# Hybrid attention, mLSTM and SwiGLU layer on one core: the first weight block taken by k into four banks, the conv columns copied later, the last 256 output columns summed apart

**Profiler page.** The page is one execution under the profiler, slowest core; times in us unless marked ns, Lnnn a source line. Parts: engine busy times, 40 slices in busy tenths (PEclk is TensorE's granted clock), DMA queues, the critical chain, the costliest instruction groups (busy, mean ns, idle before and its releaser), DMA issues.

```text
span 390.9 us, 5336 instructions
## 1 busy us (share of the span) xinstructions
PE 381.5 (98%) x2101; PEld 327.5 (84%) x2101; DVE 241.3 (62%) x312; ACT 199.1 (51%) x246; POOL 36.0 (9%) x46
## 2 busy tenths in 40 slices
PE   7999999999999999999999999999999999999993
PEld 6999998777788888888878888888888888888882
DVE  3868868648529576569548683745738366473224
ACT  5862997554675546063447463552726437163014
POOL 3996000000000010000110000000000000000002
PEclk9999999999999999999999999999999999999997
DMA  7997176944535589626335757548184472920002
GB/s 260 274 288 260 36 239 225 329 143 124 191 115 174 166 311 324 210 91 202 139 107 199 239 177 246 177 147 297 58 289 146 176 252 76 316 107 0 0 0 108
DMA packets 48697, 70.55 MB, mean 180 GB/s; under 512 B 2300, under 2 KB 33064, under 8 KB 48680
## 3 DMA queue, kind: packets, MB, share of 16 engines
q1 hardware_dynamic: 48520, 70.05, 53.9%
q10 hardware_dynamic: 160, 0.27, 0.2%
HBM read 69.26 MB, written 1.05 MB: 180 GB/s over the span
## 4 chain that ended last, share of the span: by engine, by line
PE 87%; DVE 6%; DMA 3%; ACT 1%; issue 1%; POOL 0%; SPq 0%; POOLq 0%; ACTq 0%
PE pa L1102 19%; PE pp L1111 14%; PE pp L1112 14%; PE pp L1113 14%; PE pa L1104 10%; DVE w_lo L718 2%; PE pa L1112 2%; PE pa L1111 2%; PE pa L1113 2%; DVE region_a L739 2%; DMA w_raw<-in_w_in 2%; PE pp L1082 1%; DMA x_sb<-in_x 1%; PE pp L1084 1%; PE pp L1083 1%; PE pa L1390 1%
## 5 line engine op out<-in xcount | busy, mean ns | idle before, releaser
L718 DVE TENSOR_TENSOR w_lo<-w_raw,w_hi 128x2048 fp32r<-128x2048 f32 x38 | 86.4, 2285 | 36.6 <-ACT w_hi L433 36.4
L433 ACT ACTIVATE w_hi<-w_raw 128x2048 fp32r<-128x2048 f32 x38 | 72.7, 1917 | 26.0 <-PE pp L1113 14.8
L1102 PE MATMUL pa<-hT,w_hi 128*128 128x512 f32 x320 | 79.9, 392 | 0.0
L1102 PEld LDWEIGHTS pa<-hT,w_hi 128*128 128x128 f32 x320 | 58.2, 189 | 10.8
L1038 DVE TENSOR_TENSOR w_lo<-w_raw,w_hi 128x2048 fp32r<-128x2048 f32 x24 | 53.6, 2287 | 8.9 <-ACT w_hi L684 8.9
L1111 PE MATMUL pp<-w_hi,hT 128*128 128x512 f32 x128 | 51.2, 400 | 0.0
L1113 PE MATMUL pp<-w_lo,hT 128*128 128x512 f32 x128 | 49.9, 390 | 0.0
L1112 PE MATMUL pp<-w_hi,hT 128*128 128x512 f32 x128 | 49.9, 390 | 0.0
L1104 PEld LDWEIGHTS pa<-hT,w_lo 128*128 128x128 f32 x320 | 43.7, 190 | 3.1
L1104 PE MATMUL pa<-hT,w_lo 128*128 128x256 f32 x320 | 44.6, 282 | 0.0
L684 ACT ACTIVATE w_hi<-w_raw 128x2048 fp32r<-128x2048 f32 x24 | 44.0, 1899 | 0.0
(11 more groups left out here) (218 smaller groups left out, 526.7 us busy)
## 6 DMA issues: line engine op xcount, KB each, us to landing
w_raw<-in_w_in SPq DMA_DIRECT2D x21, 1024.0 KB, 5.2
w_raw<-in_w_ffn_gate SPq DMA_DIRECT2D x11, 1024.0 KB, 5.4
w_raw<-in_w_ffn_up SPq DMA_DIRECT2D x11, 1024.0 KB, 6.3
w_raw<-in_w_ffn_down SPq DMA_DIRECT2D x11, 1024.0 KB, 6.6
w_raw<-in_w_o SPq DMA_DIRECT2D x4, 1024.0 KB, 5.6
w_raw<-in_w_out_attn SPq DMA_DIRECT2D x2, 1024.0 KB, 5.0
w_raw<-in_w_out_mlstm SPq DMA_DIRECT2D x2, 1024.0 KB, 5.1
x_sb<-in_x SPq DMA_DIRECT2D x4, 256.0 KB, 3.5
```

What stands on the lines that cost most here:

```text
L433: nc.scalar.activation(w_hi[:, slot_of(c), :], w_raw[:, c % RAW, :], ACT.Copy).then_inc(hi_ready, 1)
L718: nc.vector.tensor_tensor(w_lo[:, slot_of(c), :], w_raw[:, c % RAW, :], w_hi[:, slot_of(c), :].bitcast(F32), ALU.subtract).then_inc(lo_rea ...
L1102: mm(banks[:, f, :], w_hi[:, s, w[k]], hT[:, k], start=(k == 0), stop=False)
```

**Starting point.**

| | before |
|---|---|
| time, median of 3 runs | 394.87 us (393.46 to 395.36) |
| profiled execution, its own time | 392.98 us |
| its span | 390.9 us |
| granted TensorE clock, mean | 0.995 |
| PE busy | 381.5 us, 98% of the span |
| DVE, ACT, POOL busy | 241.3, 199.1, 36.0 us |
| x tile 1, last half: issued, read by DVE | 2.18 us, 6.21 us |
| norm of half 1 on DVE, tile 0 (L859 at 6.83 us) | 0.48 us |
| first gate matmul (L1145) starts | 22.11 us |
| first matmul of chunk 2 (L1082) starts | 24.00 us |
| last matmul (L1113): start, length | 383.79 us, 0.39 us |
| last store's issue on ACT's queue (L703) | 387.83 us |

**Computes.**

```python
def rms_norm(x, g):
    y = x * lax.rsqrt(jnp.mean(x * x, axis=-1, keepdims=True) + 1e-6)
    return y * g

def causal_depthwise_conv(x, w):          # four taps along the tokens
    xp = jnp.pad(x, ((0, 0), (3, 0), (0, 0)))
    y = xp[:, 0:s] * w[0]
    for j in range(1, 4):
        y = y + xp[:, j:j + s] * w[j]
    return y

h = rms_norm(x, mix_norm_g)
proj = h @ w_in
(q_a, k_a, v_a, q_m, k_m, v_m, o_m, i_m, f_m, g_a, g_m) = jnp.split(proj, split_points, axis=-1)
y_a = attention(q_a, k_a, v_a)            # 8 heads, causal, ALiBi slopes
q_m, k_m = jnp.split(silu(causal_depthwise_conv(concat(q_m, k_m), conv_qk)), 2, axis=-1)
log_i = i_m + b_igate
log_f = log_sigmoid(f_m + b_fgate)
y_m = head_layer_norm(mlstm(q_m, k_m, v_m, log_i, log_f) * sigmoid(o_m), mlstm_norm_g)
merged = sigmoid(g_a) * (y_a @ w_out_attn) + sigmoid(g_m) * (y_m @ w_out_mlstm)
x = x + merged @ w_o
h = rms_norm(x, ffn_norm_g)
x = x + (silu(h @ w_ffn_gate) * (h @ w_ffn_up)) @ w_ffn_down
return rms_norm(x, final_norm_g)
```

**Modification.** Chunks 0 and 1 hold no longer 256 feature columns each with all eight k, but all 512 columns of the first block with k 0 to 3 and k 4 to 7; PE sums four feature tiles in the four banks of pp, and chunks 2 and 3 go to pa. x is loaded in two DMAs and chunk 0 in two; the conv rows and the norm gain are loaded on ACT's queue. ACT norms half 1 of x and DVE half 0; the last four transposes of x (tile 1, half 1) come behind the hi products of chunk 0. DVE makes the lo part of chunk 0's first half, which GpSimd made, and GpSimd starts its masks when the fourth hT_lo is set. The copy of the conv columns comes behind the lo part of chunk 2, conv 0 and 1 are made one after the other behind the lo part of chunk 5, and the log of the forget gate is moved up. At the end the columns 768 to 1023 of tile 1 get their last product in a bank of their own and are added and squared apart (DVE), GpSimd makes one gain product and only the power of each norm, and the sums of the squares are added on DVE. Below is the core of the diff.

```diff
-        xT = [pa[:, 0, 0:S], pp[:, 1, 0:S], pp[:, 2, 0:S], pp[:, 3, 0:S],
...
+        xT = [pa[:, k % 4, k // 4 * S:(k // 4 + 1) * S] for k in range(KT)]
...
@@ -268,7 +271,7 @@
             if c < C_OUT:
                 b, h = divmod(c, 2)
-                if b < FEATURE_MAJOR:
+                if 0 < b < FEATURE_MAJOR:
...
@@ -290,27 +293,21 @@
...
+                    sp.wait_ge(first_half_lo, 1)
                 if c == 0:
-                    for n, loaded in enumerate((*piece_loaded, chunk_loaded[0])):
...
+                    sp.dma_start(as_source(w_raw[:, 0, 0:CH // 2], src), src[:, 0:2]).then_inc(first_half_loaded, 16)
+                    sp.dma_start(as_source(w_raw[:, 0, CH // 2:CH], src), src[:, 2:4]).then_inc(chunk_loaded[0], 16)
...
-            for t in range(T):
-                for h in range(2):
-                    sp.dma_start(x_t[:, t, HALVES[h]], x_d[:, t, HALVES[h]]).then_inc(x_loaded[t][h], 16)
+            sp.dma_start(x_t[:, 0], x_d[:, 0]).then_inc(x_loaded[0], 16)
+            sp.dma_start(x_t[:, 1], x_d[:, 1]).then_inc(x_loaded[1], 16)
             for c in range(C_FFN + 2):
                 load(c, chunk_source(c))
-                if c == 0:
-                    sp.dma_start(vec_rows[0:4, :], mlstm_norm_g.rearrange("a (h p) -> (a h) p", p=P)).then_inc(vec_loaded, 16)
-                    sp.dma_start(vec_rows[4:36, :], conv_qk.rearrange("a j (f p) -> (a j f) p", p=P)).then_inc(vec_loaded, 16)
+                if c == 1:
...
@@ -379,11 +376,7 @@
...
-            for n in range(2):
-                part = slice(PIECES[n], PIECES[n + 1])
-                pool.wait_ge(piece_hi[n], 1)
-                nc.gpsimd.tensor_tensor(w_lo[:, 0, part], w_raw[:, 0, part], w_hi[:, 0, part].bitcast(F32),
-                                        ALU.subtract).then_inc(piece_lo, 1)
+            pool.wait_ge(hT_lo_set, 4)
...
                 rsqrt(n)
+            def out_gain(t, h):
+                pool.wait_ge(x3_done[2 * t + h], 1)
+                nc.gpsimd.tensor_tensor(rb_t[:, t, HALVES[h]], x_t[:, t, HALVES[h]], gain_fin[:, HALVES[h]], ALU.mult
+                                        ).then_inc(gained[2 * t + h], 1)
+            def out_rsqrt(t):
+                pool.wait_ge(x3_meansq_set[t], 1)
+                nc.gpsimd.tensor_tensor(rstd[:, 4 + t:5 + t], meansq[:, 4 + t:5 + t], minus_half[:, 0:1],
+                                        ALU.pow).then_inc(rstd_done, 1)
+            pool.wait_ge(gain_fin_loaded, 16)
+            out_gain(0, 1)
+            out_rsqrt(0)
+            out_rsqrt(1)
...
+            def tap3(n):
+                act.wait_ge(chunk_used, max(n + 1, 2))
+                if n == 0:
...
+                for ft in (2 * n, 2 * n + 1):
                     col = 4 + 3 * 8 + ft
...
-            norm_half0(0)
-            act.wait_ge(piece_loaded[0], 16)
-            nc.scalar.activation(w_hi[:, 0, 0:512], w_raw[:, 0, 0:512], ACT.Copy).then_inc(piece_hi[0], 1)
-            norm_half0(1)
+            norm_half1(0)
+            act.wait_ge(first_half_loaded, 16)
+            nc.scalar.activation(w_hi[:, 0, 0:512], w_raw[:, 0, 0:512], ACT.Copy).then_inc(row_hi[0], 1)
             act.wait_ge(gcol_set, 1)
             for k in range(4):
                 xT_hi(k)
             act.wait_ge(chunk_loaded[0], 16)
             nc.scalar.activation(w_hi[:, 0, CH // 2:CH], w_raw[:, 0, CH // 2:CH], ACT.Copy).then_inc(hi_ready, 1)
+            norm_half1(1)
+            split_hi(1)
             for k in range(4, KT):
                 xT_hi(k)
-            for c in range(1, AHEAD):
...
+                if c == 3:
+                    tap3(3)
                 split_hi(c + AHEAD)
...
-                if c < 4:
-                    tap3(c)
-                elif c < 8:
+                if c == 1:
+                    tap3(0)
+                    tap3(1)
+                    act.wait_ge(gate_rows_set, 1)
+                    nc.scalar.activation(row_l, row_l, ACT.Exp).then_inc(exp1_done, 1)
+                    act.wait_ge(exp1_done, 1)
+                    nc.scalar.activation(row_l, row_l, ACT.Ln, bias=1.0).then_inc(log_done, 1)
+                elif c == 2:
+                    tap3(2)
+                elif c in (4, 5, 6, 7):
                     copy_qk(c)
...
+            def out_square(n, ready, cols):
+                act.wait_ge(ready, 1)
+                if n:
+                    act.wait_ge(x3_squares, n)
+                nc.scalar.activation(o_sb[:, 0:cols.stop - cols.start], x_t[:, n // 2, cols], ACT.Square, scale=D ** -0.5,
+                                     accum_out=sumsq[:, 8 + n:9 + n]).then_inc(x3_squares, 1)
+            def out_scale(t, h, ready):
+                act.wait_ge(gained[2 * t + h], 1)
+                act.wait_ge(rstd_done, 5 + t)
+                nc.scalar.activation(rb_t[:, t, HALVES[h]], rb_t[:, t, HALVES[h]], ACT.Copy, scale=rstd[:, 4 + t:5 + t]
+                                     ).then_inc(ready, 1)
+            out_square(0, x3_done[0], HALVES[0])
+            out_square(1, x3_done[1], HALVES[1])
+            out_square(2, x3_done[2], HALVES[0])
+            out_square(3, x3_part_done, QUARTERS[2])
+            out_scale(0, 0, out00_ready)
+            out_scale(0, 1, out01_ready)
+            out_scale(1, 0, out10_ready)
+            act.wait_ge(out10_ready, 1)
+            act.dma_start(out_d[:, 1, HALVES[0]], rb_t[:, 1, HALVES[0]]).then_inc(stored, 16)
...
@@ -845,34 +863,38 @@
...
             for t in range(T):
-                dve.wait_ge(x_loaded[t][1], 16)
                 if t:
+                    dve.wait_ge(gain_turned, 1)
+                    nc.vector.tensor_copy(gcol[:, :], pa[:, 3, 0:KT]).then_inc(gcol_set, 1)
                     dve.wait_ge(square_dve, 1)
+                dve.wait_ge(x_loaded[t], 16)
...
-                nc.vector.tensor_scalar(rb_t[:, t, HALVES[1]], x_t[:, t, HALVES[1]], rstd[:, t:t + 1], None,
-                                        ALU.mult).then_inc(half1_normed, 1)
-            dve.wait_ge(piece_loaded[1], 16)
-            nc.vector.tensor_copy(w_hi[:, 0, 512:1024], w_raw[:, 0, 512:1024]).then_inc(piece_hi[1], 1)
+                nc.vector.tensor_scalar(rb_t[:, t, HALVES[0]], x_t[:, t, HALVES[0]], rstd[:, t:t + 1], None,
+                                        ALU.mult).then_inc(half0_normed, 1)
+            dve.wait_ge(first_half_loaded, 16)
+            nc.vector.tensor_copy(w_hi[:, 0, 512:1024], w_raw[:, 0, 512:1024]).then_inc(row_hi[1], 1)
             dve.wait_ge(gcol_set, 1)
-            for k in range(KT):
+            for k in range(4):
                 xT_lo(k)
+            dve.wait_ge(row_hi[0], 1)
+            dve.wait_ge(row_hi[1], 1)
+            nc.vector.tensor_tensor(w_lo[:, 0, 0:CH // 2], w_raw[:, 0, 0:CH // 2],
+                                    w_hi[:, 0, 0:CH // 2].bitcast(F32), ALU.subtract).then_inc(first_half_lo, 1)
             dve.wait_ge(hi_ready, 1)
             nc.vector.tensor_tensor(w_lo[:, 0, CH // 2:CH], w_raw[:, 0, CH // 2:CH],
                                     w_hi[:, 0, CH // 2:CH].bitcast(F32), ALU.subtract).then_inc(lo_ready, 1)
-            dve.wait_ge(vec_turned, 1)
-            nc.vector.tensor_copy(vcol[:, :], pp[:, 1, 0:36]).then_inc(vcol_set, 1)
+            for k in range(4, KT):
+                xT_lo(k)
             for c in range(1, AHEAD):
                 split_lo(c)
                 if c == 2:
+                    dve.wait_ge(vec_turned, 1)
+                    nc.vector.tensor_copy(vcol[:, :], pa[:, 3, 0:36]).then_inc(vcol_set, 1)
                     dve.wait_ge(wif_hi_set, 1)
                     nc.vector.tensor_tensor(wif[:, :, 64:100], wif_pad, wif[:, :, 0:36].bitcast(F32), ALU.subtract
                                             ).then_inc(wif_lo_set, 1)
...
+                if c == 3:
+                    conv(3)
                 split_lo(c + AHEAD)
-                if c < 4:
-                    conv(c)
+                if c == 1:
+                    conv(0)
+                    conv(1)
+                elif c == 2:
+                    conv(2)
...
@@ -1041,30 +1069,39 @@
...
+            def out_meansq(t, squares, first, rest):
+                dve.wait_ge(x3_squares, squares)
+                nc.vector.scalar_tensor_tensor(out=meansq[:, 4 + t:5 + t], in0=first, scalar=EPS, in1=rest,
+                                               op0=ALU.add, op1=ALU.add).then_inc(x3_meansq_set[t], 1)
...
+            residual(0, 0, pp[:, 0, :], ffn_out_done, 1, x3_done[0])
+            dve.wait_ge(x3_done[0], 1)
+            nc.vector.tensor_tensor(rb_t[:, 0, HALVES[0]], x_t[:, 0, HALVES[0]], gain_fin[:, HALVES[0]], ALU.mult
+                                    ).then_inc(gained[0], 1)
+            residual(0, 1, pp[:, 1, :], ffn_out_done, 2, x3_done[1])
+            residual(1, 0, pp[:, 2, :], ffn_out_done, 3, x3_done[2])
+            out_meansq(0, 2, sumsq[:, 8:9], sumsq[:, 9:10])
+            residual(1, 1, pp[:, 3, :], ffn_out_done, 4, x3_part_done)
```

(163 more changed lines are left out.)

59 lines of the change are left out of this document (14 added, 45 removed).

**Outcome.** Run time stayed within half a per cent, down by 0.42%.

| | before | changed |
|---|---|---|
| time, median | 393.77 us (393.21 to 395.36, 13 runs) | 392.22 us (391.44 to 394.02, 13 runs) |
| ratio | | 0.9958, 95% interval 0.9944 to 0.9971 |
| profiled execution, time and span | 392.98 and 390.9 us | 394.02 and 391.6 us |
| median span of the timed executions | 391.6 us | 389.8 us |
| first matmul of chunks 0, 2 and 6 in the profile | 9.98, 24.00, 48.80 us | 10.92, 25.88, 50.02 us |

The change gains 1.6 us. The two profiled executions say the reverse, 390.9 against 391.6 us: the one of before is 0.7 us under the median span of its kernel, the one of the changed kernel 1.8 us over. They can be used for stretches, not for the sum.

A forecast was written before the change was run, and what follows sets the result against it. PE, busy 98% of the span with nearly unchanged work, bounds the kernel; only first product, PE's waits and tail can give time. Net 0.3 us ahead of the tail plus 0.4 us in it: 0.7 us less, 394.2 us, range 392.8 to 395.4.

The forecast's parts named there:

- the wait of 0.6 us ahead of chunk 6: PE's wait before chunk 6 in the earlier profile, claimed to go since conv 1 is done by then.
- a loss at conv 0: DVE's conv 0 now comes late for chunk 4, claimed to cost about 0.3 us.
- chunk 2 starts about where it did: Head: despite the changed first product, stall and gates wait, chunk 2 was claimed to start about where it did before.
- A first product at 9.2 us: Head: the first matmul, at 9.98 us before, was put at 9.2 us.
- The stall of 0.4 us for the second half of chunk 0: Head: four tiles per k ask for chunk 0's second half before ACT has rounded it, about 0.4 us.
- The gates: Head: DVE's lo part of the gate columns comes later, so the gates wait about 0.6 us; before, 0.7 us slack.
- the norm that was to end 1.0 us sooner: Head: DVE's norm releasing the last transposes, 1.49 us beside GpSimd's lo part, should end 1.0 us sooner without it.
- The step on chunk 6 and conv 0: PE's 0.6 us wait ahead of chunk 6 goes, conv 0 late for chunk 4 costs about 0.3; net 0.3 us gained.
- The tail: End of kernel: shorter last addition and squares and fewer GpSimd steps save 0.9 us, 0.5 given back; net 0.4 us.
- the power on GpSimd beside DVE's gain product: Tail: GpSimd's power meets DVE's gain product as its sum met a DVE product before, giving back 0.5 us.
- The other side: GpSimd's and DVE's late work holds gates and conv 0 over 1 us each, 396 us; slower by over 0.5% had 0.06.

**Why the prediction was wrong on the size of the gain.**

The measured change is a gain of 1.6 us (392.22 against 393.77 us, ratio 0.9958, 0.9944 to 0.9971), within 0.5%. Forecast were a gain of 0.7 us and a time of 394.2 us, in a range from 392.8 to 395.4 us. The time came out 2.0 us lower: 1.1 us of that is the level from which the forecast was set off, 0.9 us the gain.

**The main cause.** Two limits lay side by side ahead of chunk 6, the seventh 1 MB block of weights in PE's order, and the later of them counted. The head set when PE could get there. The other limit was DVE's third conv (conv 2): in four profiles with the old order of DVE's work it ended 26.97 us behind the start of ACT's rounding of chunk 3, and chunk 6 may not begin before it. The change moved both. x comes in two DMAs: with x alone in four again the changed kernel took 393.62 us, ratio 0.9989 (0.9971 to 1.0007) to the kernel before. And the log of the gates runs beside a conv: in the kernel before, x in two DMAs was worth nothing alone (393.52 us, ratio 0.9996), and with DVE's gate rows one chunk sooner as well it took 392.73 us, ratio 0.9978 (0.9965 to 0.9992). That is 0.9 of the 1.6 us, of which the gate rows alone may hold a part: PE stood 0.25, 0.60 and 0.71 us for conv 2 in three profiles with x in four DMAs, and the gate rows were not timed without the x DMAs. The other 0.7 us belongs to the rest of head, bank and conv order, and in part perhaps to the tail, and was not split further: with the old tail put back, the changed kernel took 392.17 us, ratio 0.9955.

**What failed first: the wait of 0.6 us ahead of chunk 6 was read from one quick execution and taken for an ordinary one.** The forecast gave that wait back, from a profile in which chunk 6 started at 48.80 us. The profiled execution took 392.98 us, 1.9 us under the median known then (394.87 us) and 0.8 under the later one (393.77 us). Chunk 3's rounding started at 21.68 us in it and at 22.01, 22.29 and 22.53 us in three other profiles with the old order on DVE, and with it chunk 6, at 49.12, 49.41 and 49.64 us. Counting back from the median spans (an estimate), chunk 6 starts at about 49.5 us in an ordinary execution of before and at about 48.2 us in the changed kernel. That is 1.3 us gained ahead of the tail where 0.3 was forecast: 0.7 us since the start was later than the profile showed, and 0.3 us since a loss at conv 0, below, did not come. The known times beside the profiled execution's own gave reason to expect it.

**The level.** The forecast was set off from 394.87 us, a median of three; thirteen runs gave 393.77. The measured ratio on 394.87 us gives 393.2 us, inside the range. The range had no room for the level and the gain being off the same way.

**The step "chunk 2 starts about where it did" came out in one profile of two.** A first product at 9.2 us and chunk 2 at about 24.0 us were forecast. With the old tail put back the first product started at 9.40 us and chunk 2 at 24.31 us; in the profile of the whole change it was 10.92 and 25.88 us, as the weights landed late. From the first product to chunk 2 it took 14.9 and 15.0 us (14.0 before). The parts were not all right. The stall of 0.4 us for the second half of chunk 0 did not occur: ACT had it by 12.8 us, when PE came to it. The gates waited 0.4 us, where 0.6 was forecast. And the norm that was to end 1.0 us sooner was no limit: with GpSimd only started later, the norm fell from 1.49 to 0.49 us, the first product came 0.1 us sooner behind DVE's square of x, and the time stayed at a ratio of 0.9997. In the changed kernel the first product waits for weights, as ACT stood 3.13 us for the first half of chunk 0 in one profile and 1.38 us in the one with the old tail.

**The step on chunk 6 and conv 0: the wait went, the new one did not come.** 0.6 us were to be saved and 0.3 lost, since conv 0 would come late for chunk 4. From chunk 2 to chunk 6 the changed kernel takes 24.1 us (24.8 before), which is PE's own work without a wait. The 0.3 us was mis-sized; it is zero.

**The tail: right in kind, its size not resolved.** 0.4 us were forecast. The issue of the last store comes 0.54 us closer behind the last matmul (3.11 against 3.65 us), and the power on GpSimd beside DVE's gain product took 0.93 us where it takes 0.57 alone, so it gives back 0.36 us where 0.5 was forecast. Timed alone in the kernel before the tail is worth 0.2 us, ratio 0.9995 (0.9982 to 1.0007), which is not told from zero, nor from 0.4. The Trainium skill, "GPSIMD Engine Reference", section "1. Specifications", has GpSimd's SBUF interfaces shared with VectorE, with contention for DVE instructions with two SBUF inputs; by that rule the power is held while the gain product runs, and the 0.93 us agrees.

**The other side.** That the gates and conv 0 would be held over 1 us each, giving 396 us, did not happen: 0.4 us and nothing.

**What to carry to other kernels.**

Ahead of a sum, set the profiled execution's own time beside the median: where it is far off, the head of the trace is not the ordinary one, and one profile more is worth more than finer sums. Where the bottleneck waits for another engine's chain, move the head and the chain together: here the sooner head alone measured as nothing (ratio 0.9996), and with the chain shortened too 0.9978. Follow such a chain back to what starts it, here the landing of one block of weights. A DMA split for an earlier first piece delays the last piece, and here the last one released the work.

**What the runs showed of the hardware.**

**A wait of PE was followed by the lower clock, in one profile.** In the kernel before with x in two DMAs and nothing else, PE stood 0.97 us ahead of chunk 6, and soon behind it the granted clock fell to the lower of its two levels, 1.2 GHz, though PE was busy again. Busy time, granted clock (the figure before the last two) and DMA of that kernel by stretch:

```profile
48.40:49.40 1.00, 0.04 (x1) 0.02 (x1) 1.00 (x4) 1.00 (x1) 0.00 (x0) 1.00 0.96 297
49.40:51.00 1.60, 1.59 (x11) 1.60 (x12) 1.60 (x1) 1.59 (x4) 0.00 (x0) 0.79 1.04 401
51.00:53.00 2.00, 2.00 (x11) 2.00 (x11) 2.00 (x6) 2.00 (x3) 0.00 (x0) 0.50 0.27 51
53.00:55.00 2.00, 2.00 (x16) 2.00 (x15) 2.00 (x5) 1.69 (x4) 0.00 (x0) 0.81 0.96 330
55.00:57.00 2.00, 2.00 (x18) 1.97 (x17) 1.08 (x1) 1.99 (x5) 0.00 (x0) 1.00 0.43 166
```

There the matmuls of 256 columns start 0.21 us apart in place of 0.12, and from chunk 6 to the first matmul of chunk 8 it takes 14.4 us where the other profiles have 12.9: 1.5 us more. That execution took 395.43 us, 1.9 above its median. With 0.6 and 0.7 us of wait at the same place the clock stayed, and so it did behind the 2.47 us of the changed kernel's head, so the length of the wait alone does not decide. The Trainium skill, "TensorE: Matmul & The Clock Gate", section "What's actually happening", has the same two levels, 1.2 and 2.4 GHz, and the gate set by how busy the engine has been; the fall behind the wait agrees, while nothing here shows why the longer wait of the head had none.

**x in two DMAs is there sooner than in four.** Each issue takes SP's queue about 0.45 us: four take 1.81 us, the last issued at 2.18 us; of two the last is issued at 1.25 us. Tile 1's square on DVE started at 6.21, 6.44, 6.65 and 7.40 us with four DMAs and at 5.39, 5.39, 5.43 and 5.66 us with two. It is about 1 us sooner and steadier. Whether the sooner issue or the longer rows of 4 KB make it was not separated.

**The last store's landing varies by 0.4 us.** From its issue to the end of the span it took 3.0 to 3.5 us over eight profiles, whatever the tail. A difference of this size between two spans says nothing of the change.
